# Turning the places of an expert's rows from pair to pair in a one-pass mixture of experts

### What is the reference?

```python
for e in range(N_EXPERTS):                              # 32 experts, D_EXPERT = 256, all float32
    he = jax.nn.silu(t @ w_gate[e]) * (t @ w_up[e])     # t: 544 x 1024
    out = out + combine[:, e:e + 1] * (he @ w_down[e])  # combine: two entries of a token are not zero
```

### What was edited?

The table of numbers that the ranks are compared with becomes 0 to 63 twice in a row, and each pair compares with a window of 64 of it that starts elsewhere. In pair c rank r lies in place (r + 4 (3c mod 8)) mod 64: the turns are 0, 12, 24, 4, 16, 28, 8 and 20 places, then the same again. The rows of an expert that are in use, their number and the number of empty ones stay.

```diff
@@ -605,7 +605,7 @@
-            for out, pattern, base, mult in ((iota, [[1, P]], 0, 0), (w32, [[-1, NE]], NE, 0),
+            for out, pattern, base, mult in ((iota, [[0, 2], [1, CAP]], 0, 0), (w32, [[-1, NE]], NE, 0),
                                              (w4, [[-1, NG]], NG, 0), (tok_id, [[P, 5]], 0, 1),
@@ -1306,7 +1306,8 @@
 
                 if c >= 2:
                     dve.wait_ge(idx_done, count(p, c - 1))
-                V.tensor_tensor(onehot[c % 2], iota[:, 0:CAP].unsqueeze(1).unsqueeze(1).to_broadcast([P, 5, 2, CAP]),
+                turn = CAP - 4 * (3 * c % 8)
+                V.tensor_tensor(onehot[c % 2], iota[:, turn % CAP:turn % CAP + CAP].unsqueeze(1).unsqueeze(1).to_broadcast([P, 5, 2, CAP]),
                                 posm[:, :, 2 * c:2 * c + 2].unsqueeze(3).to_broadcast([P, 5, 2, CAP]),
                                 ALU.is_equal).then_inc(oh_ready, 1)
```

### Where does the old version spend its time?

How to read it: one execution, slowest core, us unless ns; L and a number is a source line. 1 busy time by engine, 2 the same in 40 slices (tenths; PEclk the granted TensorE clock), 3 DMA queues, 4 the chain that set the end, 5 groups by cost and what they waited for, 6 DMA issues and landing times.

```text
span 621.4 us, 8785 instructions
## 1 busy us (share of the span) xinstructions
PE 525.6 (85%) x3452; PEld 313.3 (50%) x3452; DVE 262.0 (42%) x596; ACT 112.8 (18%) x213; POOL 84.6 (14%) x122
## 2 busy tenths in 40 slices
PE   0459999799999989999976999999997768787791
PEld 0448898588888877445553443333332223232240
DVE  5349928896146310565447132322332122101356
ACT  4601180010000153232121111111111001100011
POOL 1000053000011221121111111111111011100002
PEclk9988999999999999999997799999999999989986
DMA  8999024968659759643498499999999999997543
GB/s 278 347 423 281 6 14 95 187 233 323 258 199 51 157 200 401 246 141 119 170 365 373 127 374 419 417 416 417 414 416 418 416 418 414 417 400 283 192 200 143
DMA packets 35961, 173.44 MB, mean 279 GB/s; under 512 B 6860, under 2 KB 9132, under 8 KB 23552
## 3 DMA queue, kind: packets, MB, share of 16 engines
q1 hardware_dynamic: 28032, 153.44, 67.3%
q0 software_dynamic: 7888, 19.43, 10.3%
HBM read 164.13 MB, written 15.41 MB: 289 GB/s over the span
## 4 chain that ended last, share of the span: by engine, by line
PE 56%; SPq 24%; DMA 11%; DVE 5%; issue 2%; ACT 1%; POOL 0%; DVEq 0%; POOLq 0%; ACTq 0%
PE bank L1470 19%; SPq L428 12%; SPq L440 11%; PE bank L1608 9%; DMA arena<-in_w_ada 6%; PE bank L1726 6%; DMA arena<-in_w_exp 4%; PE bank L1755 3%; PE bank L1454 3%; PE bank L1599 3%; PE bank L1656 2%; PE bank L1784 2%; PE bank L1567 1%; PE bank L1561 1%; PE bank L1526 1%
## 5 line engine op out<-in xcount | busy, mean ns | idle before, releaser
L1726 PE MATMUL bank<-arena 128*64 128x512 f32 x512 | 114.3, 594 | 14.8 <-DMA arena<-in_w_exp 13.5
L1470 PE MATMUL bank<-arena 128*128 128x272 f32 x512 | 123.4, 402 | 3.7 <-ACT arena L710 3.7
L1470 PEld LDWEIGHTS bank<-arena 128*128 128x128 f32 x512 | 98.8, 195 | 26.1 <-issue 5.7
L930 DVE TENSOR_TENSOR arena<-arena 128x16 f32<-128x16 f32 (+15 forms) x201 | 95.5, 475 | 22.3 <-ACT arena L795 14.8
L1726 PEld LDWEIGHTS bank<-arena 128*64 128x64 f32 x512 | 40.1, 137 | 86.4 <-issue 83.2
L1755 PE MATMUL bank<-arena 128*64 128x512 f32 x256 | 61.9, 627 | 16.9 <-issue 6.6
L1608 PE MATMUL bank<-arena 128*128 128x512 f32 x128 | 56.7, 596 | 0.0
L1340 DVE TENSOR_TENSOR arena<-arena,bank 128x256 f32<-128x256 f32 x16 | 6.7, 421 | 112.5 <-ACT arena L885 112.5
L1454 PE MATMUL bank<-arena 128*32 128x128 f32 x768 | 26.8, 298 | 31.0 <-DMA arena<-in_w_ada 28.1
L1755 PEld LDWEIGHTS bank<-arena 128*64 128x64 f32 x256 | 19.4, 142 | 49.1 <-issue 39.9
L650 POOL DMA_INDIRECT expert_rows<-arena x16 | 16.2, 1012 | 198.8 <-DVE arena L1356 170.8
(11 more groups left out here) (182 smaller groups left out, 464.5 us busy)
## 6 DMA issues: line engine op xcount, KB each, us to landing
arena<-in_w_exp SPq DMA_DIRECT2D x64, 1024.0 KB, 22.8
arena<-in_w_exp SPq DMA_DIRECT2D x64, 512.0 KB, 19.0
arena<-in_w_ada SPq DMA_DIRECT2D x16, 1024.0 KB, 7.2
arena<-in_w_ada SPq DMA_DIRECT2D x4, 2048.0 KB, 20.1
arena<-in_w_in SPq DMA_DIRECT2D x4, 2048.0 KB, 15.8
arena<-in_w_out SPq DMA_DIRECT2D x2, 2048.0 KB, 13.5
arena<-expert_rows SPq DMA_DIRECT2D x4, 1024.0 KB, 7.8
arena<-in_x_prompt SPq DMA_DIRECT2D x4, 512.0 KB, 7.7
```

The lines of the kernel that those rows point to most:

```text
L930: link(V.tensor_tensor(out, a, b, op))
L1470: ins = mm(bk[:, 0:HTOK], w[:, k, P * f:P * (f + 1)], hT[:, k, HTOK * h:HTOK * (h + 1)], start=(k == 0), stop=(k == KT - 1))
L1726: ins = mm(out[CAP * e:CAP * (e + 1), :], x[:, 4 * h + kk, CAP * e:CAP * (e + 1)], slot[(2 * c + e) % NSLOT][h][:, kk, :], start=(h == 0 a ...
```

### How long did it take before?

| what | value |
|---|---|
| time, median of 3 runs | 620.4 us (620.26 to 622.63) |
| the profiled execution's own time | 623.31 us |
| its span in the profile | 621.4 us |
| TensorE (PE) busy | 525.6 us, 85% |
| VectorE (DVE) busy | 262.0 us, 42% |
| DMA, read and written | 164.13 MB and 15.41 MB, 289 GB/s over the span |
| share of the hardware queue (weights) and the software queue (gathers, scatters) | 67.3% and 10.3% of 16 engines' span |

### What happened to the run time?

Faster: a run takes 1.2% less time than it did.

The change made the kernel faster: 612.92 us median (612.49 to 613.52, four runs) against 620.55 us before, a ratio of 0.9878 with a 95% interval of 0.984 to 0.9916. The profiled execution took 612.89 us and its span is 610.8 us. Bytes, packets and instructions are those of before (173.44 MB, 35,961 packets, 8,785 instructions).

What follows compares the result with a forecast made beforehand. The prediction took the pairs to be bound by DMA, with unevenly loaded engines. Up to 4.5 us earlier last weights, less 0.9 us of remaining slope, gave 3.6 us off: 616.8 us, range 614.8 to 620.4.

Steps and rivals of the forecast that it cites:

- the DMA engines bound the pairs, with a lag among them: In the pairs, 16 engines move 414 GB/s without a gap from 400 to 560 us; some engines finish later.
- The fall of the rate from 360 to 127 GB/s: End of the pairs' stream, 556 to 566 us: those slices hold 2.69 MB, 6.5 us at 414 GB/s.
- empty places travel as small packets and keep their engine: Software queue of the pairs: about 1,404 rows of 4 KB, yet 3,062 packets for 21 transfers of 128 places.
- place p goes to engine p mod 16: Gathers and scatters: ranks starting at place 0 give the first engines one row more per expert than the last.
- 64 rows and 10 us of lag: Over 32 experts, gathered and scattered, first engines get up to 64 rows more; at 0.158 us each, 10 us.
- rows dealt in another order: Strongest way to no gain: another dealing order leaves the lag, 620.4 us; time within 0.5% had chance 0.40.
- The size of the lag: End of the pairs: even loads would land the last weights 3.5 to 4.5 us earlier, and TensorE can follow.
- 0.9 us off for a slope left within four engines: Turns in steps of four leave about 3/16 of the lag, 0.9 us at the heaviest engine.
- nothing moves elsewhere: Behind the pairs nothing moves, and VectorE's compare keeps its size.

### Why the forecast had the lag, the wrong map and half the size

The forecast was 616.8 us, 3.6 us less than before; measured were 612.92 us, 7.6 us less than the 620.55 us beside it.

**The main cause.** The kernel before gave some DMA engines more rows than others, and the weights waited for the engine that was furthest behind. A list transfer of 128 places gives each of the 16 engines four neighbouring places and the four that lie 32 further on, in one expert's half. An expert's rows always started at place 0 and its empty places were always its last ones. By the reference's routing, counted over the gathers of all 16 pairs and the scatters of the first 14, the heaviest engine carried 190 rows where the mean is 125. At 159 ns for a row's packet and 9 ns for an empty place's, that is 65 x 0.150 = 9.8 us over the mean. With the change it is 144 rows, 19 over the mean, 2.8 us. The trace shows the lag in the weights: a transfer of 1 MB adds to its semaphore 16 times, read here as once for each engine. At the end of the stream the last one was complete 8.7 us after the mean of its 16 increments, and 3.3 us after it with the change: 5.4 us less. The stage, from the first weight issue after 340 us to the landing that the last pair's matmuls wait for, shrank from 213.8 to 208.3 us: 5.5 us. Four more kernels, the changed one with other turns, bear it out:

```
turn of pair c             rows, heaviest engine   last - mean   stage      time, ratio to before
none (before)                       190               8.7 us     213.8 us   620.55 us
12 in every pair                    190               8.7        213.7      619.69, 0.9983 (0.9958 to 1.0009)
32 in every second pair             190               8.2        213.0      620.41, 1.0007 (0.9973 to 1.0042)
table, uneven by blocks             190               9.7        214.0      619.06, 0.9987 (0.9955 to 1.0019)
16 in every second pair             170               4.9        209.3      614.82, 0.991  (0.9879 to 0.9941)
4 (3c mod 8) (the change)           144               3.3        208.3      612.92, 0.9878 (0.984 to 0.9916)
```

The table is one of 16 turns, chosen so that the rows are even over the places modulo 16 and uneven over the blocks. Beside the four other turns the kernel before took 619.33 us in the median of 31 runs. Each stage is of one profile; the four kernels that gain nothing lie within 1.0 us of each other.

**That the DMA engines bound the pairs, with a lag among them, was right.** The rate was 414 GB/s before and 415 after from 400 to 560 us. The fall of the rate from 360 to 127 GB/s between 556 and 566 us was read as engines finishing one after another, and the 16 increments, 16.8 us apart before and 6.8 after, show that they did.

**That empty places travel as small packets and keep their engine was right.** They show as 4-byte packets of 9 ns. Had the rows been dealt out anew without the empty places, turning them would have done nothing.

**That place p goes to engine p mod 16 was wrong, and it is the step that failed.** A table of turns that is even modulo 16 took 619.06 us, no gain; a turn by 16 places in every second pair, which changes nothing modulo 16, took 614.82 us, 4.5 us less than the median of the kernel before beside it. The forecast's 64 rows and 10 us of lag between the first and the last engine came from that rule, and it was luck that the slope of the rate had the same length. By the blocks it is 136 rows (190 and 54), since places 32 to 35, which go with places 0 to 3, hold rows in 16 of the 32 experts, and places 60 to 63, which go with 28 to 31, in one. Counted by the routing, the rule modulo 16 puts 154 rows on the heaviest engine before and 134 with the change, 3.0 us less; by the blocks it is 190 and 144, 6.9 us less. The forecast held that rows dealt in another order would leave the lag and the time as they were. They were dealt in another order, and the time fell all the same, because turns in steps of four happen to move whole blocks: that too was luck.

**The size of the lag was the mis-sized term.** The forecast took the slope from 556 to 566 us as the whole of the lag, which made 3.5 to 4.5 us at the end; it used 4.5 and took 0.9 us off for a slope left within four engines, so 3.6 us. The increments give 8.7 us before and 3.3 us left with the change, so 5.4 us. The 16 increments of one transfer spread over 16.8 us, not 10. At both ends the slope is covered: the rate stayed at 381 to 434 GB/s from 540 to 556 us, while engines that were done with the gate and up weights could go on with the down weights behind them, and from 566 us on the next loads fill the idle engines. The 0.9 us rested on the rule modulo 16 as well, and with blocks of four a turn by four leaves nothing within a block; what is left is that the counts of rows differ.

**That nothing moves elsewhere is not contradicted, but the one pair of profiles shows more than the stage.** Of the 10.6 us between the two spans, 5.5 lie in the stage, 3.7 ahead of it and 1.65 in the last matmuls, 12.20 us before and 10.55 after; 0.2 us go the other way. The 3.7 us are not the change's: 3.4 of them were there at about 180 us, before the changed comparison runs, and the three kernels without a gain other than the one before started the stage at 350.5, 351.3 and 353.5 us. The 1.65 us are not from the rows either: the table of turns, which gained nothing, also had 10.55 us, and the turn by 16, which gained, had 12.25. The medians differ by 7.6 us, with an interval of 5.2 to 9.9 us; 5.5 us of it are shown to come from the evened engines. What the other 2 us are stays open. Chance is enough for them: the 31 later runs of the kernel before had a median of 619.33 us, 1.2 us under the 620.55 us of its four runs here, and spread from 615.79 us, at a mean granted clock of 0.969, to 623.61 us, at 0.951; the four runs of the changed kernel had 0.961 to 0.966.

**What stays open.** The count of rows orders the gains rightly, but not in proportion: 20 rows less on the heaviest engine (3.0 us) gave 4.5 us in the stage, 46 less (6.9 us) gave 5.5. Between heaviest and lightest engine the count gives 136 rows before (20.4 us, where the increments spread over 16.8) and 40 with the change (6.0 us, where they spread over 6.8). Whether some engines are slower of themselves was not tried.

### What carries over to other kernels?

Where a list transfer has empty places that always lie at the same spot, its bytes fall on the same DMA engines every time, and a large transfer beside it that is spread over all 16 engines waits for the heaviest. Look at the spread of the 16 increments of one transfer's semaphore, and at whether it grows, before trusting a steady GB/s; the slope of the rate at the end of a stream understates it when other transfers stand behind. Read the map of places to engines before forecasting with it: here the packets of two gathers that ran with no other transfer beside them had it before the change. Then turn the used places by whole blocks of the engines' share (here four places, period 32), and count per engine by that map: a turn by 32 or by an equal amount each time gains nothing.

### What did the runs show of the hardware?

- The map of places to engines in a gather by a list goes by blocks of four with a period of 32 within each half of 64. That the time repeats with 32 and not with 16 is seen from the turns of every second pair: by 32 gave a ratio of 1.0007, by 16 gave 0.991. That the blocks are of four is seen from the packets of a gather of 40 and 33 rows with no weights beside it: two engines end on a row, and one ends on a row with three empty places behind it. For scatters the map was not read from the packets. The rule is that of the Trainium skill, "DMA: Bandwidth & Descriptors", section "The descriptor swizzle", for a plain transfer; the runs here agree with it for transfers by a list.
- A lag among the engines builds up over 200 us and does not show in the rate: with increments some 17 us apart at the end the engines together still moved 414 GB/s from 400 to 560 us. A weight transfer landed 22.6 us after its issue in the median, longer than the lag, so an engine that was ahead should have had work queued; that reason was not tested.
- The last matmuls started at the lower clock in four of the six profiled kernels (a mean of 0.57 to 0.60 in 4 us) and at full clock in two, by no pattern of the turns. TensorE's granted clock in the 4 us in which they start (stretch, length, busy times, clock, DMA share, GB/s), before, then after, then with the table of 16 turns that gained nothing:

```profile
590.00:594.00 4.00, 3.56 (x5) 1.63 (x6) 0.00 (x0) 0.00 (x0) 0.00 (x0) 0.57 1.02 430
```

```profile
581.00:585.00 4.00, 3.51 (x8) 1.63 (x9) 0.00 (x0) 0.00 (x0) 0.00 (x0) 1.00 1.01 428
```

```profile
588.00:592.00 4.00, 4.00 (x10) 1.72 (x10) 0.45 (x1) 0.00 (x0) 0.00 (x0) 1.00 1.01 426
```

A mean of 0.57 is most of the stretch at the lower level, 1.2 of 2.4 GHz. Ahead of it TensorE had been busy 8.02 of 10 us before, 7.80 after and 7.51 with the table, at the full clock, with gaps of waiting for the scatter and for the rows to come back. The last matmuls took 12.20 us there against 10.55, so the lower clock cost 1.65 us.
